# Stick-breaking attention with the queries on partitions: sigmoids and a reversed scan in place of softplus, a triangular product and a running rescale

## The chip, the cores and the metric

One Trainium2 chip, one of its cores. The metric is the device time of one execution in microseconds.

## The reference

One layer: h = RMSNorm(x) of 2048 rows x 1024, one combined projection, three groups of heads (8 stick-breaking, 4 differential, 4 cross-attention into 256 memory tokens), each gated by silu, then an output product, a norm and the residual. All in float32. The change touches the stick-breaking group alone (head width 64):

```python
z = jnp.einsum('bqhd,bkhd->bhqk', qb, k).astype(jnp.float32) * scale
strict = key_idx[None, :] < q_idx[:, None]
log_1mb = jnp.where(strict, jax.nn.log_sigmoid(-z), 0.0)
between = lax.cumsum(log_1mb, axis=3, reverse=True) - log_1mb
w = jnp.where(strict, jnp.exp(jax.nn.log_sigmoid(z) + between), 0.0)
return jnp.einsum('bhqk,bkhd->bqhd', w.astype(v.dtype), v)
```

In words: a query gives key k the weight beta_k = sigmoid(z_k) times the product of (1 - beta) over all keys between k and the query.

## The kernel before, in words

Everything is written out by hand: each engine has its own program, with semaphores between them; a wait stands in front of the instruction that needs it, and whatever the engine has behind it waits too. The stages follow one another: norm and transposes of x; V and gates of all heads (lines 541 to 578); the stick-breaking stage; memory keys and values; cross-attention beside the projections for the differential heads; differential attention (lines 754 to 830 on TensorE, L793 its transposes, L809 its values, L1639 its GpSimd subtraction); the output product. Products that need more than one pass of precision are done as fp32r pairs or triples: ScalarE writes a rounded high part, VectorE (or GpSimd) the remainder, and TensorE multiplies the parts.

The stick-breaking stage before the change has keys on partitions. A step is one block of 128 keys against a tile of 512 queries; a head has 40 steps (4 tiles; tile t has 4t + 4 key blocks, the last four of them on the diagonal with 512, 384, 256 and 128 queries left). For each step i:

- TensorE: scores z = k.q in two fp32r products (L606, L607), a bf16 mask product on the diagonal (L609);
- ScalarE: Exp of z (L977), Ln(1 + .) (L982): softplus; VectorE: min and max against z and the limit (L1335), a cast to the high part (L1338); GpSimd: the remainder (L1620);
- TensorE: minus a lower triangle of ones times high part and remainder, added onto z in PSUM (L618); ScalarE: Exp of that (L989), the weights;
- TensorE: per 128 queries weights (held) x V with a column of ones (streamed, 65 columns), fp32 (L632, two records in the profile for each product); VectorE: the accumulator of the tile times (1 minus the weights' sum), plus the new part (L1352, L1355).

TensorE's slot i issues the scores of step i, the sums of step i-3 and the values of step i-4; five PSUM banks hold z, two hold values. Beside this run the projections (L586 to L588, three products of 512 columns for each of 8 parts of the contraction) of the tiles ahead, four slots with two parts each, at the slots in `SB_PROJECT`; their evacuation into the stacked operands `sb_s`, `sb_ma`, `sb_mb` (L997 on ScalarE, L1362 and L1365 on VectorE), and the split of the next head's projection weights (L892, L1216). SP stores a tile's output and loads the next head's V. Seven heads are a hardware loop on each engine, the last is written out.

Of the kernel before, what the change touches and what calls it, by code (L numbers as in the profile page):

```python
# [30 lines left out]
F32 = mybir.dt.float32  # L31
# [4 lines left out]
ALU = mybir.AluOpType  # L36
# [21 lines left out]
Z_MAX = 44.0  # L58
# [33 lines left out]
KEYS = 8 * P  # L95
# [30 lines left out]
def build(nc, x, mem, positions, w_wide, w_narrow, w_out, g_pre, g_post, g_mem, g_subln,  # L126
          df_lambda, const_sq, const_col, out):
    ctx = ExitStack()
    with ctx:
# [17 lines left out]
        negtri = sb("negtri", [P, P], F32R)  # L147
# [17 lines left out]
        with ExitStack() as a:  # L165
            ring_r = sb("ring_r", [P, 6, TQ], F32R, a)
# [6 lines left out]
        with ExitStack() as first:  # L173
# [63 lines left out]
        hi_tmp, lo_tmp = spare[:, 0], spare[:, 1]  # L237
        X_SUM, X_SRC = 4, 5
        psf = ps[:].rearrange("p b n -> p (b n)")

# [22 lines left out]
        def col(k, u, n=1):  # L263
# [12 lines left out]
        sb_z, sb_e, sb_ln, sb_sp, sb_hi, sb_lo, sb_cum, sb_w, sb_o, sb_acc, sb_ch = (  # L276
            sem("sb_" + n) for n in ("z", "e", "ln", "sp", "hi", "lo", "cum", "w", "o", "acc", "ch"))
        sb_zero = sem("sb_zero")
        sb_v, sb_yout = [sem("sb_v0"), sem("sb_v1")], [sem("sb_yout0"), sem("sb_yout1")]
# [31 lines left out]
        def _(sp):  # L311

            for one in (ht_ps, *vg_out, sb_o, sb_acc, *sb_yout):
                sp.sem_inc(one, 1)
# [23 lines left out]
            for i in range(1, SB + 7):  # L338
# [5 lines left out]
                if i == SB + 1:  # L344
                    sp.wait_ge(h_rows, SB)
                    sp.wait_ge(ht_ps, 1 + SB)
                    sp.wait_ge(const_ok, 6)
                    sp.dma_start(red[:].bitcast(I32), positions.broadcast_to((P, S))).then_inc(pos_in, 16)
# [31 lines left out]
            def load_v(h, first, end):  # L380
                sp.dma_start(v1[:, first:end, 0:HD], v_rows[h][:, first:end, :]).then_inc(sb_v[first > 0], 16)

            def stick(h, more):
                sp.wait_ge(w_lo_ok, h * DC + (C_SB + 1) * DC)
                sp.dma_start(w_raw_n, w_narrow[h + 1]).then_inc(w_raw_in, 16)
                for t in range(NT):
                    if t == NT - 1 and more:
                        sp.wait_ge(sb_o, h * N_ST + (1 + SB_STEPS.index((NT - 1, 4, 0))))
                        load_v(h + 1, 0, 4)
                        sp.wait_ge(sb_o, h * N_ST + (1 + N_ST))  # L390
                        load_v(h + 1, 4, SB)
                    sp.wait_ge(sb_acc, 1 + h * N_ST + (SB_LAST[t] + 1))
                    sp.dma_start(y_rows[t][:, :, bass.ts(h, HD)], acc[:, t % 2]).then_inc(sb_yout[t % 2], 16)

            load_v(0, 0, 4)
            load_v(0, 4, SB)
            with sp.Fori(0, SB_H - 1) as h:
                stick(h, True)
            stick(SB_H - 1, False)


            sp.wait_ge(sb_acc, 1 + SB_H * N_ST)
# [124 lines left out]
        def _(pe):  # L527

            pe.wait_ge(const_ok, 6)
# [51 lines left out]
            def project(c, n, bank, done, part=None):  # L581
                for dc in range(DC) if part is None else range(2 * part, 2 * part + 2):
# [8 lines left out]
                if part in (None, 3):  # L591
                    mm.then_inc(done, 1)


            def sb_scores(h, i):
                t, kb, j0 = SB_STEPS[i % N_ST]
                if kb == 0:
                    n = i // N_ST * NT + t + 1
                    pe.wait_ge(sp_act, h * 12 + 3 * n)
                    pe.wait_ge(sp_dve, h * 8 + 2 * n)  # L600
                if i >= 5:
                    pe.wait_ge(sb_w, h * N_ST + (i - 4))
                z = ps[:, Z_BANK[i % 5], j0 * P:TQ]
                cols = slice(t * TQ + j0 * P, (t + 1) * TQ)
                diag = kb >= 4 * t
                pe.matmul(z, sb_s[:, kb * P:(kb + 1) * P], sb_ma[:, cols], start=True, stop=False)  # L606
                mm = pe.matmul(z, sb_s[:, kb * P:(kb + 1) * P], sb_mb[:, cols], start=False, stop=True)  # L607
                if diag:
                    mm = pe.matmul(ps[:, Z_BANK[i % 5], j0 * P:(j0 + 1) * P], ident_b[:], sb_mask[:], start=False, stop=True,  # L609
                                   skip_group_check=True)  # L610
                mm.then_inc(sb_z, 1)


            def sb_sums(h, i):
                j0 = SB_STEPS[i % N_ST][2]
                pe.wait_ge(sb_lo, h * N_ST + (i + 1))
                for part in (sp_hi, ring_r):
                    mm = pe.matmul(ps[:, Z_BANK[i % 5], j0 * P:TQ], negtri[:], part[:, i % 4, j0 * P:TQ], start=False, stop=True,  # L618
                                   skip_group_check=True)
                mm.then_inc(sb_cum, 1)  # L620


            def sb_values(h, i):
                t, kb, j0 = SB_STEPS[i % N_ST]
                if i % N_ST == 0:
                    pe.wait_ge(sb_v[0], h * 16 + (16 * (i // N_ST) + 16))
                if i == SB_STEPS.index((1, 4, 0)):
                    pe.wait_ge(sb_v[1], h * 16 + 16)
                pe.wait_ge(sb_acc, 1 + h * N_ST + max(0, i - 1))
                pe.wait_ge(sb_w, h * N_ST + (i + 1))  # L630
                for j in range(j0, 4):
                    mm = pe.matmul(ps[:, 4 + i % 2, j * (HD + 1):(j + 1) * (HD + 1)], ring[:, 4 + i % 2, j * P:(j + 1) * P],  # L632
                                   v1[:, kb, :], start=True, stop=True)
                mm.then_inc(sb_o, 1)

            pe.wait_ge(vg_ok, 8 * (N_V + N_G + 1))

            def sb_slot(h, i, more):
                for ahead, n, at in SB_PROJECT:
                    if at <= i < at + 4 and (more or not ahead):  # L640
                        if i == at:
                            k = ahead * NT + n
                            pe.wait_ge(sp_act, h * 12 + 3 * k)
                            pe.wait_ge(sp_dve, h * 8 + 2 * k)
                        project(h + (C_SB + ahead), n, 7, sp_ps, i - at)
                if more or i < N_ST:
                    sb_scores(h, i)
                if 3 <= i and (more or i < N_ST + 3):
                    sb_sums(h, i - 3)
                if 4 <= i and (more or i < N_ST + 4):  # L650
                    sb_values(h, i - 4)

# [5 lines left out]
            pe.wait_ge(sb_zero, 1)  # L658
            for i in range(SB_LEAD):
                sb_slot(0, i, True)  # L660
            with pe.Fori(0, SB_H - 1) as h:
                for i in range(SB_LEAD, SB_LEAD + N_ST):
                    sb_slot(h, i, True)
            for i in range(SB_LEAD, SB_LEAD + N_ST):
                sb_slot(SB_H - 1, i, False)
# [212 lines left out]
        def _(act):  # L878
# [93 lines left out]
            def sb_exp_z(h, i):  # L972
                j0 = SB_STEPS[i % N_ST][2]
                if i >= 4:
                    act.wait_ge(sb_cum, h * N_ST + (i - 3))
                act.wait_ge(sb_z, h * N_ST + (i + 1))
                nc.scalar.activation(ring[:, i % 4, j0 * P:], ps[:, Z_BANK[i % 5], j0 * P:], ACT.Exp).then_inc(sb_e, 1)  # L977

            def sb_log(h, i):
                j0 = SB_STEPS[i % N_ST][2]  # L980
                act.wait_ge(sb_e, h * N_ST + (i + 1))
                nc.scalar.activation(ring[:, i % 4, j0 * P:], ring[:, i % 4, j0 * P:], ACT.Ln, bias=1.0).then_inc(sb_ln, 1)  # L982

# [715 lines left out]
```

## Time and profile before

| | us |
|---|---|
| median of 3 runs | 2179.9 (2173.05 to 2181.28) |
| the profiled execution, its own time | 2183.18 |
| its span, first to last instruction | 2181.4 |
| busy: TensorE / VectorE / ScalarE / GpSimd | 1911.6 / 1336.0 / 1085.9 / 549.2 |

The busy times are sums over instructions, and TensorE's ends are modelled: two matmuls' bars overlap, so what one costs is the distance between the starts of consecutive ones. The profile's durations are those of one execution. "PE" is TensorE's matmuls, "PEld" its weight loads, "DVE" VectorE, "ACT" ScalarE, "POOL" GpSimd.

### The profile page before, as it was taken

How to read it: one execution, taken by the hardware profiler on the slowest of the kernel's cores; microseconds unless marked ns; L12 is line 12 of the kernel's file. 1: busy time of each engine (PE TensorE's matmuls, PEld its weight loads, DVE VectorE, ACT ScalarE, POOL GpSimd, SP SyncE). 2: the span in 40 equal slices, each digit the busy share in tenths (PEclk: the TensorE clock that was granted, in tenths of full speed). 3: DMA queues.
4: the chain of work that ended last, by engine and by line, in shares of the span. 5: the costliest groups of instructions: out<-in, count | busy, mean ns of one | idle time of the engine just before them, and what ended most of it. 6: DMA issues, size and time to landing. Idle time of an engine off the chain costs nothing.

```text
span 2181.4 us, 34524 instructions
## 1 busy us (share of the span) xinstructions
PE 1911.6 (88%) x11552; PEld 1608.5 (74%) x11552; DVE 1336.0 (61%) x2803; ACT 1085.9 (50%) x2406; POOL 549.2 (25%) x436
## 2 busy tenths in 40 slices
PE   6999997999999999999998689985888888858887
PEld 6999996777877778787777577764566666647776
DVE  7607885667676767676768223342778887824443
ACT  6412112666566666565757223332778787722121
POOL 0000000444444444343435000010444444410000
PEclk9999998999999999898989599997889998979999
DMA  6322221010100010000000212236304040024443
GB/s 217 91 68 63 87 96 44 6 25 5 27 5 25 5 25 7 22 7 22 7 22 9 68 54 78 78 115 147 82 15 95 15 93 5 6 94 145 141 146 107
DMA packets 121860, 129.20 MB, mean 59 GB/s; under 512 B 81936, under 2 KB 94992, under 8 KB 120464
## 3 DMA queue, kind: packets, MB, share of 16 engines
q1 hardware_dynamic: 121744, 127.86, 20.4%
q8 instruction: 47, 0.77, 0.2%
q14 instruction: 69, 0.57, 0.1%
HBM read 85.89 MB, written 41.94 MB: 59 GB/s over the span
## 4 chain that ended last, share of the span: by engine, by line
PE 61%; DVE 17%; ACT 7%; issue 7%; DMA 5%; SPq 1%; POOL 1%; DVEq 0%; ACTq 0%; POOLq 0%
PE ps L632 6%; PE ps L586 6%; PE ps L587 5%; PE ps L588 5%; PE ps L573 4%; PE ps L575 4%; PE ps L618 4%; PE ps L574 4%; DVE small L1475 3%; PE ps L809 3%; DMA gb<-gate_scr 3%; PE ps L606 3%; PE ps L767 2%; PE ps L607 2%; PE ps L793 2%
## 5 line engine op out<-in xcount | busy, mean ns | idle before, releaser
L1620 POOL TENSOR_TENSOR ring_r<-ring,sp_hi 128x512 fp32r<-128x512 f32 (+1 forms) x320 | 358.8, 1121 | 836.5 <-DVE sp_hi L1338 836.5
L632 PEld LDWEIGHTS ps<-v,ring 128*128 128x128 f32 x2176 | 303.5, 202 | 37.1 <-issue 13.3
L632 PE MATMUL ps<-v,ring 128*128 128x65 f32 x2176 | 299.7, 280 | 4.9 <-ACT ring L989 3.3
L977 ACT ACTIVATE ring<-ps 128x512 f32<-128x512 f32 (+1 forms) x320 | 170.4, 532 | 255.0 <-PE ps L607 193.7
L1639 POOL TENSOR_TENSOR p<-p 128x1024 f32<-128x1024 f32 (+4 forms) x96 | 169.6, 1776 | 247.4 <-ACT p L1124 247.4
L586 PE MATMUL ps<-ht_hi,w_hl 128*128 128x512 f32 x448 | 201.5, 450 | 29.8 <-DVE ring L1432 9.4
L573 PE MATMUL ps<-w_hl,ht_hi 128*128 128x256 f32 x768 | 212.9, 277 | 0.7 <-DVE w_hl L1216 0.6
L574 PE MATMUL ps<-w_hl,ht_hi 128*128 128x256 f32 x768 | 212.6, 277 | 0.0
L575 PE MATMUL ps<-w_hl,ht_lo 128*128 128x256 f32 x768 | 212.6, 277 | 0.0
L1335 DVE SCALAR_TENSOR_TENSOR ring<-ring,ps 128x512 f32<-128x512 f32 (+1 forms) x320 | 191.9, 600 | 30.2 <-ACT ring L982 29.1
L1475 DVE TENSOR_REDUCE small<-ps 128x1 f32<-128x1024 f32 (+4 forms) x192 | 168.7, 906 | 50.6 <-PE ps L767 25.1
L1115 ACT ACTIVATE p<-ps,small 128x1024 f32<-128x1024 f32 (+4 forms) x192 | 164.2, 862 | 67.3 <-DVE small L1479 61.8
L1352 DVE SCALAR_TENSOR_TENSOR acc<-ps,acc 128x256 f32<-128x256 f32 (+3 forms) x288 | 108.8, 378 | 141.4 <-PE ps L632 135.3
L989 ACT ACTIVATE ring<-ps 128x512 f32<-128x512 f32 (+1 forms) x320 | 170.1, 532 | 39.7 <-PE ps L618 36.8
L587 PE MATMUL ps<-ht_lo,w_hl 128*128 128x512 f32 x448 | 185.9, 415 | 0.0
L588 PE MATMUL ps<-ht_hi,w_hl 128*128 128x512 f32 x448 | 185.5, 414 | 0.0
L982 ACT ACTIVATE ring<-ring 128x512 f32<-128x512 f32 (+1 forms) x320 | 180.6, 564 | 1.6
L809 PE MATMUL ps<-at,v 128*64 128x128 f32 x1088 | 163.7, 293 | 0.0
L606 PE MATMUL ps<-sb_ma,sb_s 128*128 128x512 f32 (+1 forms) x320 | 140.6, 439 | 24.6 <-DVE sb_s L1365 22.1
L767 PE MATMUL ps<-df_k,df_q 96*128 96x512 f32 (+3 forms) x320 | 118.0, 455 | 49.2 <-ACT p L1115 30.3
L618 PE MATMUL ps<-sp_hi,negtri 128*128 128x512 f32 (+1 forms) x320 | 133.2, 416 | 31.4 <-POOL ring_r L1620 31.4
L573 PEld LDWEIGHTS ps<-w_hl,ht_hi 128*128 128x128 f32 x768 | 144.7, 188 | 1.2 <-DVE ring L1323 1.0
(179 smaller groups left out, 4003.6 us busy)
## 6 DMA issues: line engine op xcount, KB each, us to landing
w_raw<-in_w_narrow SPq DMA_DIRECT2D x18, 512.0 KB, 4.0
xb<-in_x SPq DMA_DIRECT2D x16, 512.0 KB, 4.0
gate_scr<-ring SPq DMA_DIRECT2D x64, 128.0 KB, 1.8
w_raw<-rot_scr SPq DMA_DIRECT2D x32, 256.0 KB, 3.7
qk_scr<-w_hl SPq DMA_DIRECT2D x32, 256.0 KB, 3.4
yb<-y_scr SPq DMA_DIRECT2D x16, 512.0 KB, 5.8
gb<-gate_scr SPq DMA_DIRECT2D x16, 512.0 KB, 6.6
xr<-in_x SPq DMA_DIRECT2D x16, 512.0 KB, 5.4
```

The source lines that it names most:

```text
L573: pe.matmul(dst, ht_hi[:, dc, s:s + P], w_hi(WIDE, dc), start=(dc == 0), stop=False)
L574: pe.matmul(dst, ht_hi[:, dc, s:s + P], w_lo(WIDE, dc), start=False, stop=False)
L575: mm = pe.matmul(dst, ht_lo[:, dc, s:s + P], w_hi(WIDE, dc), start=False, stop=(dc == DC - 1))
L586: pe.matmul(ps[:, bank, :], w_hi(NARROW, dc), ht_hi[:, dc, cols], start=(dc == 0), stop=False)
L587: pe.matmul(ps[:, bank, :], w_hi(NARROW, dc), ht_lo[:, dc, cols], start=False, stop=False)
L588: mm = pe.matmul(ps[:, bank, :], w_lo(NARROW, dc), ht_hi[:, dc, cols], start=False, stop=(dc == DC - 1))
L606: pe.matmul(z, sb_s[:, kb * P:(kb + 1) * P], sb_ma[:, cols], start=True, stop=False)
L618: mm = pe.matmul(ps[:, Z_BANK[i % 5], j0 * P:TQ], negtri[:], part[:, i % 4, j0 * P:TQ], start=False, stop=True, skip_group_check=True)
L632: mm = pe.matmul(ps[:, 4 + i % 2, j * (HD + 1):(j + 1) * (HD + 1)], ring[:, 4 + i % 2, j * P:(j + 1) * P], v1[:, kb, :], start=True, stop= ...
L809: mm = pe.matmul(ps[0:HD, 7, o0:o0 + P], v, at[:, G % 3, n * P:(n + 1) * P], start=(kb == 0), stop=(kb == row))
L1475: least = nc.vector.tensor_reduce(df_stat(s, (0, 2, 0, 2, 6, 6)[j] + m), df_ps(j)[:, 0:keys], AXX, ALU.min)
L1620: nc.gpsimd.tensor_tensor(ring_r[:, i % 4, j0 * P:], ring[:, i % 4, j0 * P:], sp_hi[:, i % 4, j0 * P:].bitcast(F32), ALU.subtract).then_in ...
```

## The change

Queries are now on partitions. A unit is one block of 128 queries (a row r, 0 to 15) against up to 1024 keys: rows 0 to 7 have one unit with (r + 1) x 128 keys, rows 8 to 15 have two, first the later keys (r - 7 blocks), then the older 1024. That makes 24 units a head (`SB_U`) and 192 in all, each engine's program written out over all of them. Keys of a unit go in groups of up to four blocks, the newest first (40 groups a head). For each unit i:

- TensorE: scores with the queries held and up to 512 keys streamed, two fp32r products per group (the second has 64 rows), mask on the newest block;
- ScalarE: sigmoid(-z) into `sb_x`, and sigmoid(z) into `ring`; GpSimd sets one column of `sb_x` to 1; VectorE: a reversed `tensor_tensor_scan` (times x, plus 0) along the keys in `sb_x`, which carries on from the newer unit of the same row; GpSimd: sigmoid times the scan moved by one column: the weights;
- TensorE: transposes of the weights, 128x128 each, into PSUM; ScalarE copies them to SBUF, for key blocks 0 to 3 (`SPLIT_KB`) rounded, with the remainder written by VectorE;
- TensorE: V held, weights streamed (128 columns), accumulated in one PSUM bank over all keys: for key blocks 0 to 3 V is held as [high | low] columns and weights' high and low part are streamed as fp32r, for the others V is held as [V | 0] and one fp32 product is done;
- per four rows: ScalarE copies the transposed output, TensorE turns it back with four products with `twice` (two identities stacked, which also add high and low parts), VectorE copies the result to `acc`.

```diff
+KEYS = 8 * P
+SB_UNITS = [unit for r in range(SB) for unit in
+            ([(r, KEYS, (r + 1) * P - KEYS), (r, 0, KEYS)] if r >= 8 else [(r, 0, (r + 1) * P)])]
+SPLIT_KB = 4
...
+SB_PROJECT = {2: (0, 2, 0, 2), 3: (0, 2, 2, 4), 4: (0, 2, 4, 6), 5: (0, 2, 6, 8),
+              7: (0, 3, 0, 1), 8: (0, 3, 1, 3), 10: (0, 3, 3, 5), 12: (0, 3, 5, 7), 13: (0, 3, 7, 8),
+              16: (1, 0, 0, 2), 17: (1, 0, 2, 4), 18: (1, 0, 4, 6), 19: (1, 0, 6, 8),
+              21: (1, 1, 0, 2), 22: (1, 1, 2, 5), 23: (1, 1, 5, 8)}
+SB_STACK = {6: 2, 14: 3, 20: 4, 0: 1}
+SB_SPLIT = {14: (0, 4), 15: (4, 8)}
+V_HI_AT, V_LO_AT = 10, 12
...
@@ tensor @@
-            def sb_sums(h, i):
...
+            def sb_scores(i):
...
+                if i >= 2:
+                    pe.wait_ge(sb_b, i - 1)
...
+                    pe.matmul(z[:, g * TQ:g * TQ + w], sb_ma[:, n % 2, cols], sb_s[:, kc, 0:w], start=True, stop=False)
+                    mm = pe.matmul(z[:, g * TQ:g * TQ + w], sb_mb[HD:P, n % 2, cols], sb_s[HD:P, kc, 0:w], start=False, stop=True)
...
+            def sb_turn(G):
...
+                pe.wait_ge(sb_w, i + 1)
+                bank_free(event)
...
+                    mm = pe.transpose(ps[:, 4 + event % 2, b * P:(b + 1) * P], w[:, at:at + P], ident[:])
...
+            def sb_values(G):
...
+                pe.wait_ge(sb_hi, G + 1)
+                if kb0 < SPLIT_KB:
+                    pe.wait_ge(sb_lo, SB_LO[G + 1])
...
+                    if kb0 < SPLIT_KB:
+                        v = sb_va[:, h % 2, kb, :]
+                        pe.matmul(dst, v, sb_at_hl[:, 0, cols], start=begin, stop=False)
+                        mm = pe.matmul(dst, v, sb_at_hl[:, 1, cols], start=False, stop=end)
+                    else:
+                        v = sb_va[:, h % 2, kb, :].bitcast(F32) if kb < 8 else sb_vb[:, kb - 8, :]
+                        mm = pe.matmul(dst, v, sb_at[:, G % 2, cols], start=begin, stop=end)
...
+            for i in range(SB_N + 4):
+                sb_scores(i)
+                for G in sb_groups(i - 3)[-1:]:
+                    sb_values(G)
+                for G in sb_groups(i - 2)[:1]:
+                    sb_turn(G)
+                sb_project(i)
+                for G in sb_groups(i - 2)[1:]:
+                    sb_turn(G)
+                    sb_values(G - 1)
+                if i - 3 in SB_LAST_UNIT:
+                    sb_turn_back(SB_LAST_UNIT.index(i - 3))
@@ scalar @@
+            def sb_sigmoids(i, part):
...
+                if part == 0:
+                    if i >= 2:
+                        act.wait_ge(sb_w, i - 1)
+                        act.wait_ge(sb_left, i)
+                    act.wait_ge(sb_s_ok, i + 1)
+                    nc.scalar.activation(sb_x[:, i % 2, 0:keys], sb_z(i, keys), ACT.Sigmoid, scale=-1.0).then_inc(sb_stay, 1)
+                else:
...
+                    nc.scalar.activation(sb_beta(i, keys), sb_z(i, keys), ACT.Sigmoid).then_inc(sb_b, 1)
...
+            act.preload_act_table_set("sigmoid_and_others")
...
+            for i in range(SB_N + 4):
+                h, u = divmod(i, SB_U)
+                sb_sigmoids(i, 0)
+                if i - 3 in SB_LAST_UNIT:
+                    sb_take_rows(SB_LAST_UNIT.index(i - 3))
+                for G in sb_groups(i - 2)[:1]:
+                    sb_out(G)
+                sb_sigmoids(i, 1)
+                for G in sb_groups(i - 2)[1:]:
+                    sb_out(G)
+                if u in SB_STACK and h < SB_H and 2 <= h * NT + SB_STACK[u] < N_TILES:
+                    sb_stack_hi(h * NT + SB_STACK[u])
...
@@ vector @@
+            def sb_scan(i):
...
+                x = sb_x[:, i % 2, 0:keys + 1][:, ::-1]
+                nc.vector.tensor_tensor_scan(x, x, nought.broadcast_to((P, keys + 1)), 1.0 if newest else sb_x[:, (i - 1) % 2, 0:1],
+                                             ALU.mult, ALU.add).then_inc(sb_left, 1)
...
+            for i in range(SB_N + 4):
+                h, u = divmod(i, SB_U)
+                sb_scan(i)
+                for G in sb_groups(i - 2):
+                    sb_rest(G)
+                if i - 3 in SB_LAST_UNIT:
+                    sb_rows(SB_LAST_UNIT.index(i - 3))
...
@@ gpsimd @@
+            for i in range(SB_N):
...
+                pool.wait_ge(sb_left, i + 1)
+                pool.wait_ge(sb_b, i + 1)
+                b = sb_beta(i, keys)
+                pool.sem_inc(pool_go, 1)
+                nc.gpsimd.tensor_tensor(b, b, sb_x[:, i % 2, 1:keys + 1], ALU.mult).then_inc(sb_w, 1)
+                sb_end(i + 2)
```

`SB_PROJECT` reads: at unit u of a head, parts begin to end of the projection of tile n, of this head (0) or the next (1); a slice is a range of parts, each of three 512-column products. `sb_rest` is VectorE's subtraction that writes the remainder of a group of key blocks 0 to 3. V of the next head is loaded a head ahead (blocks 0 to 7 have two buffers), its late half when the last units of the head have been through.

## Rows read from the trace of the kernel before

**Rows 1.** The page: busy time, and two rows of its slices.
```profile
PE 1911.6 (88%) x11552; PEld 1608.5 (74%) x11552; DVE 1336.0 (61%) x2803; ACT 1085.9 (50%) x2406; POOL 549.2 (25%) x436
...
PE   6999997999999999999998689985888888858887
...
PEclk9999998999999999898989599997889998979999
```

**Rows 2.** Windows: the whole stage, one head, its two stretches of low clock.
```profile
core 0: us, PE busy (x) PEld busy (x) DVE busy (x) ACT busy (x) POOL busy (x), PEclk, DMA share, GB/s
371.36:1197.50 826.14, 760.69 (x4305) 646.52 (x4303) 577.02 (x1372) 527.20 (x1117) 358.79 (x320) 0.93 0.06 14
...
577.16:681.61 104.45, 97.06 (x546) 82.33 (x546) 72.28 (x172) 66.15 (x142) 44.83 (x40) 0.92 0.06 15
...
583.40:590.20 6.80, 6.50 (x20) 5.64 (x21) 3.85 (x12) 2.63 (x7) 2.20 (x4) 0.50 0.48 105
...
607.40:617.50 10.10, 8.95 (x30) 7.89 (x31) 5.91 (x15) 2.99 (x6) 3.36 (x4) 0.50 0.00 0
```

**Rows 3.** Waits in the stage: total us, times, longest.
```profile
ACT ring L977 <- PE ps L607: 193.7, 137, 4.1
...
PEld ps L618 <- POOL ring_r L1620: 40.6, 40, 4.5
```

**Rows 4.** Timeline of TensorE in the stage: start, us, line, operation.
```profile
578.02 0.34 PE L618 MATMUL ps<-ring_r,negtri 128*128 128x384 f32 x1
578.19 1.00 PE L632 MATMUL ps<-v,ring 128*128 128x65 f32 x8
579.00 0.42 PE L606 MATMUL ps<-sb_ma,sb_s 128*128 128x384 f32 x1
...
579.44 0.23 PE L609 MATMUL ps<-sb_mask,ident_b 128*128 128x128 bf16 x1
579.48 0.36 PE L618 MATMUL ps<-sp_hi,negtri 128*128 128x256 f32 x1
579.68 0.28 PE L618 MATMUL ps<-ring_r,negtri 128*128 128x256 f32 x1
579.80 0.78 PE L632 MATMUL ps<-v,ring 128*128 128x65 f32 x6
580.39 0.37 PE L606 MATMUL ps<-sb_ma,sb_s 128*128 128x256 f32 x1
...
592.37 0.40 PE L587 MATMUL ps<-ht_lo,w_hl 128*128 128x512 f32 x1
592.60 0.39 PE L588 MATMUL ps<-ht_hi,w_hl 128*128 128x512 f32 x1
```

**Rows 5.** Timeline of TensorE in the differential stage: transposes and values.
```profile
1640.46 0.60 PE L793 MATMUL ps<-ident,p 128*128 128x128 f32 x4
1640.99 1.09 PE L809 MATMUL ps<-at,v 128*64 128x128 f32 x8
1643.62 0.50 PE L793 MATMUL ps<-ident,p 128*128 128x128 f32 x3
...
1645.93 0.87 PE L809 MATMUL ps<-at,v 128*64 128x128 f32 x6
```

**Rows 6.** Groups by line and shape, whole kernel: busy us, mean ns, idle before.
```profile
L1639 POOL TENSOR_TENSOR p<-p 128x1024 f32<-128x1024 f32 x40 | 94.9, 2372 | 163.7 <-ACT p L1124 163.7
L1115 ACT ACTIVATE p<-ps,small 128x1024 f32<-128x1024 f32 x80 | 88.9, 1112 | 66.4 <-DVE small L1479 61.8 <-DVE small L1475 3.3 <-PE ps L793 1.3
L1475 DVE TENSOR_REDUCE small<-ps 128x1 f32<-128x1024 f32 x80 | 96.9, 1218 | 31.1 <-PE ps L767 25.1 <-PE ps L770 4.0 <-ACT p L1124 1.7
L1320 DVE RECIPROCAL ring<-ring 128x512 f32<-128x512 f32 x32 | 107.3, 3353 | 1.1
L1259 DVE TENSOR_TENSOR ht_lo<-ps,ht_hi 128x512 fp32r<-128x512 f32 x32 | 20.5, 681 | 3.5 <-ACT ht_hi L911 3.5
L1134 ACT ACTIVATE at<-ps 128x512 f32<-128x512 f32 x32 | 19.1, 595 | 6.3 <-PE ps L793 6.2
```

More of the change, by code:

```diff
@@ L311, in _ @@
         def _(sp):
-            for one in (ht_ps, *vg_out, sb_o, sb_acc, *sb_yout):
+            for one in (ht_ps, *vg_out, *sb_yout):
                 sp.sem_inc(one, 1)
@@ L578, in _, with project @@
                     mm.then_inc(vg_ps, 1)
-            def project(c, n, bank, done, part=None):
-                for dc in range(DC) if part is None else range(2 * part, 2 * part + 2):
+            def project(c, n, bank, done, begin=0, end=DC):
+                for dc in range(begin, end):
                     if n == 0:
@@ L590, in project @@
                         mm.then_inc(w_free, 1)
-                if part in (None, 3):
+                if end == DC:
                     mm.then_inc(done, 1)
[L595 to L611, printed above, removed]
@@ L636, in _ @@
-            pe.wait_ge(vg_ok, 8 * (N_V + N_G + 1))
[L638 to L651, printed above, removed]
+            def sb_scores(i):
+                if i >= SB_N:
+                    return
+                h, row, first, keys = sb_unit(i)
+                n = row // 4
+                if row % 4 == 0 and first + keys == (row + 1) * P:
+                    pe.wait_ge(sp_act, 3 * (h * NT + n + 1))
+                    pe.wait_ge(sp_dve, 2 * (h * NT + n + 1))
+                if i >= 2:
+                    pe.wait_ge(sb_b, i - 1)
+                cols = slice(row % 4 * P, (row % 4 + 1) * P)
+                z = sb_z(i, keys)
+                for g in range(-(-keys // TQ)):
+                    w = min(TQ, keys - g * TQ)
+                    kc = sb_chunk(h, first // TQ + g)
+                    pe.matmul(z[:, g * TQ:g * TQ + w], sb_ma[:, n % 2, cols], sb_s[:, kc, 0:w], start=True, stop=False)
+                    mm = pe.matmul(z[:, g * TQ:g * TQ + w], sb_mb[HD:P, n % 2, cols], sb_s[HD:P, kc, 0:w], start=False, stop=True)
+                if first + keys == (row + 1) * P:
+                    mm = pe.matmul(z[:, keys - P:keys], sb_mask[:], ident_b[:], start=False, stop=True, skip_group_check=True)
+                mm.then_inc(sb_s_ok, 1)
@@ new lines, in sb_turn_back, with sb_project @@
+            def sb_turn_back(tile):
+                event = sb_back(tile)
+                pe.wait_ge(sb_take, tile + 1)
+                bank_free(event)
+                for j in range(4):
+                    mm = pe.matmul(ps[:, 4 + event % 2, j * HD:(j + 1) * HD], sb_ots[:, j * P:(j + 1) * P], twice[:],
+                                   start=True, stop=True)
+                mm.then_inc(sb_t, 1)
+            def sb_project(i):
+                h, u = divmod(i, SB_U)
+                if u in SB_PROJECT and h < SB_H:
+                    ahead, n, begin, end = SB_PROJECT[u]
+                    if h + ahead < SB_H:
+                        if begin == 0:
+                            pe.wait_ge(sp_act, 3 * ((h + ahead) * NT + n))
+                            pe.wait_ge(sp_dve, 2 * ((h + ahead) * NT + n))
+                        project(C_SB + h + ahead, n, 7, sp_ps, begin, end)
@@ new lines, in sb_out @@
+            def sb_out(G):
+                _, kb, n = SB_GROUPS[G]
+                event = sb_event(G)
+                act.wait_ge(sb_t, event + 1)
+                if kb < SPLIT_KB:
+                    last = max((g for g in range(G) if SB_GROUPS[g][1] < SPLIT_KB), default=-1)
+                else:
+                    last = G - 2
+                if last >= 0:
+                    act.wait_ge(sb_o, last + 1)
+                dst = sb_at_hl[:, 0, 0:n * P] if kb < SPLIT_KB else sb_at[:, G % 2, 0:n * P]
+                nc.scalar.activation(dst, ps[:, 4 + event % 2, 0:n * P], ACT.Copy).then_inc(sb_hi, 1)
@@ L1368, in sb_slot @@
[L1368 to L1377 removed]
+            def sb_scan(i):
+                if i >= SB_N:
+                    return
+                _, row, first, keys = sb_unit(i)
+                dve.wait_ge(sb_stay, i + 1)
+                dve.wait_ge(sb_one, i + 1)
+                newest = first + keys == (row + 1) * P
+                if not newest:
+                    dve.wait_ge(sb_left, i)
+                x = sb_x[:, i % 2, 0:keys + 1][:, ::-1]
+                nc.vector.tensor_tensor_scan(x, x, nought.broadcast_to((P, keys + 1)), 1.0 if newest else sb_x[:, (i - 1) % 2, 0:1],
+                                             ALU.mult, ALU.add).then_inc(sb_left, 1)
```

355 lines of the change are left out of this document (186 added, 169 removed).

## The prediction

> **What bounds the kernel now.** I read the page first: TensorE is busy 88% of the span, far above any other engine, and its row of slices sits at 9 wherever the stick-breaking stage runs, while the granted clock there is mostly 9, not 10, tenths [rows 1]. The windows cut by stage say more: from the first score to the last addition the stage takes 826.1 us, 38% of the kernel; one head of it takes 104.45 us with TensorE busy for 97.06, so it idles 7.4 us a head, and VectorE, ScalarE and GpSimd have 30 to 60 us to spare [rows 2]. Twice a head the granted clock is 0.50, the lower level of 1.2 GHz, for 6.8 and 10.1 us [rows 2]. The list of waits names the idle time: TensorE (its weight loads) waits for the GpSimd subtraction, ScalarE for scores [rows 3]. So the stage is TensorE's, with a rest of waits and a low clock.
>
> What TensorE pays per instruction is the distance of starts, since its ends are modelled: at the high clock 0.23 us for 512 columns, 0.17 for 384, 0.12 for 256, and 0.11 for each of the two records of an fp32 value product, which streams only 65 columns (eight in 0.81, six in 0.59) [rows 4]. A head holds 28 full steps and four each of 384, 256 and 128 columns. Scores: 28 x 0.46 + 4 x 2 x (0.17 + 0.12 + 0.11) = 16.1 us; masks 16 x 0.04 = 0.6; sums as the scores, 16.1; values 136 blocks x 2 x 0.11 = 29.9; projections 96 x 0.23 = 22.1. Sum 84.8 us. The other 19.6 of 104.4: 7.4 idle, up to 8.5 from 16.9 us at half clock, the rest weight loads laid bare after waits (two 256-column starts lie 0.20 apart at one place and 0.12 at the next [rows 4]).
>
> **The change, part by part, for one head.** It goes away: the two sum products, -16.1; Exp, Ln, second Exp; the min/max and cast on VectorE; the GpSimd subtraction; the running multiply-add of the accumulator. Scores and masks keep their count and widths, only their operands swap sides: 0.
>
> Transposes: 136 of 128x128. The differential stage has such ones: four take 0.53 us until the next kind starts, and four are 0.10 longer than three, so 0.11 each [rows 5]: +15.0.
>
> Values: the 78 blocks from key block 4 on are one fp32 product streaming 128 columns. The nearest rows stream as much past 64 held columns: eight records 1.09 us, six 0.87, 0.11 a record [rows 5]; with 128 held columns a record costs 0.11 too while it streams 65 [rows 4]. I take 0.11; were load and stream to add up, 0.22 is the upper end. The 58 oldest blocks become two fp32r products of 128 columns, each with its own load of the same held weights, again 0.11 each. 78 x 2 + 58 x 2 = 272 records, 29.9 us: as before, 0. The pairs buy TensorE no time.
>
> Turning back: four tiles x four fp32 products of two records: 16 x 2 x 0.11 = +3.5. Projections, stacks and weight splits stay. TensorE's own work: -16.1 + 15.0 + 3.5 = +2.4, to 87.2 us a head; +19 us in all.
>
> **The waits.** For a unit of 1024 keys the chain from its score is: first sigmoid, scan, multiply, transpose. A 1024-column activation from PSUM is 1.11 us (with its accumulator; I take 1.03, as there is none here), the GpSimd pass 2.37 [rows 6]; that Sigmoid costs what Exp does is assumed, 1.0 to 1.3. No row has a scan. One VectorE pass of 1024 is 1.22 us; the slowest operation, reciprocal, is 3.35 for 512, so 6.7 [rows 6]. Each column needs the product and the sum of the column before, so I take two passes less one start, 2.2; ends 1.2 and 6.7. The Trainium skill ("DVE: opcode table, instruction layouts, handler registers and perf-mode slots", section Datapath and trigger behaviour) says that the built-in tensor_tensor_scan runs at half throughput; by it the scan would be an estimated 2.2 us as well, by a single pass 1.2. No row here shows which.
>
> Chain: 1.03 + 2.2 + 2.37 + handoffs 0.4 = 6.0 us, and as x has two buffers it is also the least time between units of equal parity. TensorE has from 5.6 us (row 8: nine blocks) to 11.3 us (row 15) of work per pair of units, so this alone hides, within half a us.
>
> What does not hide is an order on VectorE: it issues the scan of unit i before the hi|lo remainders of unit i-2. TensorE needs the last remainder for the values it does right after the scores of unit i+1. From the end of the scores of a 1024 unit that remainder is ready after 1.03 + 2.2 + 0.68 (the 128x512 subtraction from PSUM [rows 6]) + 0.5 of handoffs = 4.4 us. In that time TensorE has, between the scores of i and those values: row 8: 2.9 us, row 9: 2.4, row 10: 3.4 (one projection slice), row 11: 3.1; from row 12 on 4.6 and more, as projection slices fill it. Among the single units row 7: 2.9, row 6: 2.6 against 4.0, row 5: 3.4 against 3.6. Idle: 1.5 + 2.0 + 1.0 + 1.3 + 1.5 + 1.4 + 0.2 = 8.9 us a head. On ScalarE the copy of a finished tile (0.60 for 512 columns [rows 6]) now stands four times a head ahead of the transposed weights' copy, and waits itself for values: 4 x 0.6 = 2.4; the stack copies, three in one piece where they were spread over two slots, some 0.7. Idle 12.0 instead of 7.4: +4.6, or +37 us for eight heads. The low clock and bare loads I leave at today's 12.2 us a head, since the share of work is alike (87.2 of about 111; 84.8 of 104.4).
>
> Ends: in the last head rows 12 to 14 have no projection slices: +2.5. The tail after the last score has a scan, a multiply, a transpose, a copy, values and the turn back where a short step was: +3 beyond the work counted. Two table loads, mostly under other waits: +1. SP's queue: the v loads and y stores wait for events long past when they are reached; V for the next head is loaded a head early, and row 8 needs its late half some 30 us after its load is free: 0. POOL's memsets (one column) and V remainders ride in 50 idle us a head: 0.
>
> Sum: 2183.2 (the profiled execution's own time) + 19 + 37 + 6.5 = 2245.7. That execution is 3.3 us over the median of the runs, so against the median **2242 us**.
>
> **Rivals.** (a) *The scan is one pass.* The remainders come 1.0 us sooner, the 8.9 shrinks to about 2.3, idle to 5.4: +19 - 16 + 5 = +8, **2188 us**, within 2165 to 2215. For it: a min and a max share one pass today. Against: there no column waits for another.
> (b) *Faster.* The old chain had three short steps of 1.8 us as cover; the new one has two units of up to 4 us. If idle falls to 4 us a head and the loss to the low clock halves to 4.2, a head changes by +2.4 - 3.4 - 4.3 = -5.3: **2138 us**. It decides in VectorE's queue: if the remainder is there before TensorE reaches the last values in rows 6 to 11 (idle under 3 us a head there), this holds. For it: both drops of the clock today lie in the short first steps; against: the listed order.
> (c) *VectorE and GpSimd get in each other's way.* Scan and multiply both read two SBUF operands all the time. If they take turns, pairs of rows 8 to 11 cost 5.5 to 7.2 us and each remainder comes up to 2.2 us later: some +10 us a head, **2320 us**. GpSimd's 2.37 us fell beside PSUM-reading VectorE work, so the rows say nothing. The Trainium skill ("GPSIMD Engine Reference", section Specifications) names contention with VectorE instructions that have two SBUF inputs; no run yet shows it.
> (d) *128 held fp32 columns don't overlap with a 128-column stream*, 0.22 a record: 156 x 0.11 = +17 a head, about **2375 us**; against it the transposes, which hold 128 columns at 0.11 [rows 5].
> That the change doesn't do what it says: the hi|lo pairs are the part where that can be, and they are priced at 0.
>
> **Numbers.** A measurement of this kernel can tell about 0.5%, 11 us, from no change. Chances: forecast 0.50 (2205 to 2275), (a) 0.22, (b) 0.15, (c) 0.09, (d) 0.04. Range 2150 to 2305: it leaves out most of (b), half of (c) and all of (d), about 0.2. Faster: 0.15 of (b), 0.04 of (a), 0.01 of the forecast = 0.20; same: 0.09 of (a), 0.03 of the forecast = 0.12; slower 0.68.
>
> **What would show it.** The stage should last some 885 us, a head 111; transposes 0.11 apart, value records 0.11; a scan of 1025 columns near 2.2 us; TensorE's longest waits on VectorE's remainder, 8 to 9 us a head, in rows 5 to 11; GpSimd's multiply at 2.4. A scan of 1.2 us gives (a), a multiply well over 2.4 with scans beside it gives (c), value records at 0.2 give (d). A stage under 800 us, or no waits on the remainder, would prove the main step wrong.

## The result, and the profile after

| | before | after |
|---|---|---|
| median of the runs | 2178.9 us (4 runs) | 2279.7 us (4 runs, 2268.6 to 2282.0) |
| ratio | 1 | 1.0457, 95% interval 1.0416 to 1.0497 |
| the profiled execution, its own time | 2183.18 | 2281.12 |

The kernel is slower by 101 us. The forecast was 2242, range 2150 to 2305: the direction and the range held, but of the loss 62 us were forecast. The page of the changed kernel answers to [rows 1] (busy times, then the granted clock in 40 slices):

```profile
PE 2015.7 (88%) x12256; PEld 1626.6 (71%) x12256; DVE 1283.8 (56%) x1911; ACT 1079.8 (47%) x2192; POOL 497.5 (22%) x508
...
PEclk9999997999999999999999869999698998979999
```

TensorE's busy time grew by 104 us, more than the kernel. VectorE, ScalarE and GpSimd all do less. The windows, as in [rows 2], for the whole stage (first score to last copy into `acc`), one head, and that head's one stretch of low clock:

```profile
372.80:1297.20 924.40, 859.91 (x5010) 660.15 (x5008) 519.16 (x478) 519.10 (x902) 306.65 (x392) 0.97 0.06 13
601.56:717.60 116.04, 108.59 (x633) 83.64 (x633) 65.05 (x60) 64.99 (x114) 38.33 (x50) 0.97 0.06 14
670.40:677.20 6.80, 6.18 (x21) 4.91 (x20) 4.17 (x6) 1.90 (x3) 3.51 (x4) 0.50 0.01 2
```

The stage grew from 826.1 to 924.4 us, and that is the whole difference. A head takes 116.0 us for 104.5. TensorE's idle time in it has not moved (7.45 us for 7.4), and the granted clock is better than before: 0.97 for 0.92, with 6.8 us at 1.2 GHz instead of 16.9. So the time went into instructions, not into waits. The timeline of TensorE says which (as [rows 4]: start, us, line, operation):

```profile
655.04 0.39 PE L640 MATMUL ps<-ht_lo,w_hl 128*128 128x512 f32 x1
655.27 0.39 PE L641 MATMUL ps<-ht_hi,w_hl 128*128 128x512 f32 x1
655.50 0.40 PE L663 MATMUL ps<-sb_s,sb_ma 128*128 128x512 f32 x1
655.82 0.49 PE L664 MATMUL ps<-sb_s,sb_mb 64*128 64x512 f32 x1
656.25 0.50 PE L663 MATMUL ps<-sb_s,sb_ma 128*128 128x512 f32 x1
656.68 0.50 PE L664 MATMUL ps<-sb_s,sb_mb 64*128 64x512 f32 x1
657.11 0.71 PE L718 MATMUL ps<-sb_at,w_raw 128*128 128x128 f32 x4
...
692.24 0.60 PE L689 MATMUL ps<-ident,ring 128*128 128x128 f32 x4
692.67 1.06 PE L718 MATMUL ps<-sb_at,w_hl 128*128 128x128 f32 x8
693.49 0.48 PE L663 MATMUL ps<-sb_s,sb_ma 128*128 128x512 f32 x1
```

The projections start 0.23 us apart, as before; four transposes take 0.43 us and eight value records 0.82, as forecast. The score products, as wide, start 0.32 and then 0.43 apart. The weight loads in the same stretch show why:

```profile
655.27 0.19 PEld L663 LDWEIGHTS ps<-sb_s,sb_ma 128*128 128x128 f32 x1
655.82 0.18 PEld L664 LDWEIGHTS ps<-sb_s,sb_mb 64*128 64x128 f32 x1 [0.36 <-issue]
656.24 0.19 PEld L663 LDWEIGHTS ps<-sb_s,sb_ma 128*128 128x128 f32 x1 [0.24 <-issue]
656.68 0.18 PEld L664 LDWEIGHTS ps<-sb_s,sb_mb 64*128 64x128 f32 x1 [0.25 <-issue]
```

L663's first load begins at 655.27, at the start of the product ahead of it, and lies under it. L664's load, of 64 rows, begins only at 655.82, when its own product does, 0.32 us after L663's start; the full-row load behind it is not taken ahead either. In the kernel before, both score products had 128 rows; [rows 4] show the first, and this is the second, from the groups by shape of the kernel before:

```profile
L607 PE MATMUL ps<-sb_mb,sb_s 128*128 128x512 f32 x224 | 95.3, 426 | 0.0
```

The change reads the second from rows 64 to 127 of `sb_mb` and `sb_s`. Adding the distances from each score product's start to the next start over one head gives 10.9 + 9.7 = 20.6 us before (L606, L607) and 15.1 + 15.8 = 30.9 after (L663, L664): +10.3 us, 82 us for eight heads. These distances hold whatever wait or low clock falls into them, so the 82 is rough; experiment 1 gives what the rows cost net.

The trace of the kernel before already had this delay, outside the changed stage. In the cross-attention stage, a 64-row product (L725) comes behind a projection product of 128 rows and 512 columns 22 times, and each time its load is not taken ahead: load and product start together, 0.32 to 0.33 us after the start of that product. One of the places, TensorE and then the load:

```profile
1297.89 0.39 PE L588 MATMUL ps<-ht_hi,w_hl 128*128 128x512 f32 x1
1298.21 0.39 PE L725 MATMUL ps<-km_hi,qm_hi 64*128 64x256 f32 x2
...
1298.21 0.19 PEld L725 LDWEIGHTS ps<-km_hi,qm_hi 64*128 64x128 f32 x2 [0.36 <-issue]
```

Waits in the stage (total us, times, longest), as [rows 3]:

```profile
PEld ps L664 <- issue: 67.4, 256, 0.7
PEld ps L718 <- ACT sb_at L1091: 37.7, 53, 2.1
PEld ps L663 <- issue: 31.4, 128, 0.4
...
PE ps L714 <- DVE sb_at_hl L1461: 23.5, 41, 1.1
```

Two of these rows are loads held up by nothing that the profile shows ("issue"): the late loads above. The wait for VectorE's remainder, forecast at 8.9 us a head, is 23.5 us in the stage, 2.9 a head. The groups by shape (busy us, mean ns), as [rows 6]:

```profile
L1453 DVE TENSOR_TENSOR_SCAN sb_x<-sb_x,small 128x1025 f32<-128x1025 f32 x80 | 187.2, 2340 | 157.7 <-ACT sb_x L1074 157.2
...
L1748 POOL TENSOR_TENSOR ring<-ring,sb_x 128x1024 f32<-128x1024 f32 x80 | 159.8, 1997 | 341.2 <-DVE sb_x L1453 337.0 <-ACT ring L1078 4.2
...
L1074 ACT ACTIVATE sb_x<-ps 128x1024 f32<-128x1024 f32 x80 | 81.9, 1024 | 123.2 <-PE ps L664 103.2 <-PE ps L666 18.3 <-POOL ring L1748 1.5
...
L1461 DVE TENSOR_TENSOR sb_at_hl<-ps,sb_at_hl 128x512 fp32r<-128x512 f32 x104 | 71.3, 685 | 46.0 <-ACT sb_at_hl L1091 44.3
```

Last, VectorE and GpSimd where a short scan follows a long unit (timeline):

```profile
601.84 0.43 DVE L1453 TENSOR_TENSOR_SCAN sb_x<-sb_x,small 128x129 f32<-128x129 f32 x1 [0.44 <-ACT sb_x L1074]
...
633.60 1.85 DVE L1453 TENSOR_TENSOR_SCAN sb_x<-sb_x,small 128x129 f32<-128x129 f32 x1
...
633.17 2.00 POOL L1748 TENSOR_TENSOR ring<-ring,sb_x 128x1024 f32<-128x1024 f32 x1 [3.32 <-DVE sb_x L1453]
```

A scan of 129 columns takes 0.43 us at the start of the head. Behind a unit of 1024 keys it takes 1.85 and ends 0.28 us after GpSimd's multiply. Once, at the start of the stage, the order is the other way round, a multiply that starts while a scan runs:

```profile
376.55 1.01 DVE L1453 TENSOR_TENSOR_SCAN sb_x<-sb_x,small 128x129 f32<-128x129 f32 x2
...
377.19 0.58 POOL L1748 TENSOR_TENSOR ring<-ring,sb_x 128x128 f32<-128x128 f32 x1 [0.73 <-DVE sb_x L1453]
```

The second of these two scans (257 columns) takes 0.67 us (0.69 elsewhere); the multiply of 128 columns takes 0.58 instead of 0.41 and ends 0.20 us after the scan.

### The profile page after: what moved, and what is told of

Same layout as the page of the kernel before. It is cut to its first block, busy times and chain, and to the rows that moved or that the text cites. A ratio compares the mean times of both kernels' runs of the same rounds, so it can differ in the third digit from the quotient of the medians.

```text
span 2279.3 us, 33305 instructions
## 1 busy us (share of the span) xinstructions
PE 2015.7 (88%) x12256; PEld 1626.6 (71%) x12256; DVE 1283.8 (56%) x1911; ACT 1079.8 (47%) x2192; POOL 497.5 (22%) x508
## 4 chain that ended last, share of the span: by engine, by line
PE 63%; DVE 17%; ACT 8%; DMA 5%; issue 5%; SPq 1%; POOL 1%; ACTq 0%; DVEq 0%; POOLq 0%
PE ps L639 5%; PE ps L640 5%; PE ps L641 5%; PE ps L718 4%; PE ps L664 4%; PE ps L626 4%; PE ps L627 4%; PE ps L628 4%; DVE small L1582 4%; DVE sb_x L1453 3%; PE ps L689 3%; PE ps L663 3%; PE ps L902 3%; DMA gb<-gate_scr 3%; PE ps L714 3%
## 5 line engine op out<-in xcount | busy, mean ns | idle before, releaser
L1453 DVE TENSOR_TENSOR_SCAN sb_x<-sb_x,small 128x129 f32<-128x129 f32 (+3 forms) x192 | 363.3, 1893 | 265.3 <-ACT sb_x L1074 262.2
L1748 POOL TENSOR_TENSOR ring<-ring,sb_x 128x128 f32<-128x128 f32 (+3 forms) x192 | 282.3, 1470 | 575.9 <-DVE sb_x L1453 513.2
L1074 ACT ACTIVATE sb_x<-ps 128x128 f32<-128x128 f32 (+3 forms) x192 | 149.0, 776 | 257.1 <-PE ps L666 125.0
L639 PE MATMUL ps<-ht_hi,w_hl 128*128 128x512 f32 x448 | 196.9, 440 | 33.0 <-DVE sb_s L1475 11.1
L689 PE MATMUL ps<-ident,ring 128*128 128x128 f32 x1088 | 167.9, 280 | 1.0 <-POOL ring L1748 1.0
L664 PE MATMUL ps<-sb_s,sb_mb 64*128 64x512 f32 (+2 forms) x320 | 149.4, 467 | 0.0
L1078 ACT ACTIVATE ring<-ps 128x128 f32<-128x128 f32 (+3 forms) x192 | 148.5, 774 | 0.0
L1091 ACT ACTIVATE sb_at<-ps 128x128 f32<-128x128 f32 (+2 forms) x192 | 99.1, 516 | 98.5 <-PE ps L689 96.1
L626 PEld LDWEIGHTS ps<-w_hl,ht_hi 128*128 128x128 f32 x768 | 144.7, 188 | 1.0 <-issue 0.5
L663 PE MATMUL ps<-sb_s,sb_ma 128*128 128x512 f32 (+2 forms) x320 | 143.6, 449 | 1.6 <-ACT ring L1078 1.6
L628 PEld LDWEIGHTS ps<-w_hl,ht_lo 128*128 128x128 f32 x768 | 144.7, 188 | 0.0
L627 PEld LDWEIGHTS ps<-w_hl,ht_hi 128*128 128x128 f32 x768 | 144.7, 188 | 0.0
```

Source lines behind the costliest of these rows:

```text
L626: pe.matmul(dst, ht_hi[:, dc, s:s + P], w_hi(WIDE, dc), start=(dc == 0), stop=False)
L627: pe.matmul(dst, ht_hi[:, dc, s:s + P], w_lo(WIDE, dc), start=False, stop=False)
L628: mm = pe.matmul(dst, ht_lo[:, dc, s:s + P], w_hi(WIDE, dc), start=False, stop=(dc == DC - 1))
L639: pe.matmul(ps[:, bank, :], w_hi(NARROW, dc), ht_hi[:, dc, cols], start=(dc == 0), stop=False)
L664: mm = pe.matmul(z[:, g * TQ:g * TQ + w], sb_mb[HD:P, n % 2, cols], sb_s[HD:P, kc, 0:w], start=False, stop=True)
L689: mm = pe.transpose(ps[:, 4 + event % 2, b * P:(b + 1) * P], w[:, at:at + P], ident[:])
```

## The experiments

Two questions: is it the 64 rows (theory) or something that came with the new chain (rivals: waits behind scan and multiply, the hi|lo pairs)? And which of the smaller terms are real?

**1. All 128 rows, alone.** The second score product reads all rows; the rows that it now reads besides hold zeros.

```diff
...
-pe.matmul(z[...], sb_mb[HD:P, n % 2, cols], sb_s[HD:P, kc, 0:w], start=False, stop=True)
+pe.matmul(z[...], sb_mb[:, n % 2, cols], sb_s[:, kc, 0:w], start=False, stop=True)
...
+nc.vector.memset(sb_mb[0:HD, :, :].bitcast(F32), 0.0).then_inc(sb_zero, 1)
```

> Edit: the changed kernel, but the second score product uses all 128 rows again, with the upper 64 rows of the held operand set to zero, as the kernel before had them; same result. Theory (the 64-row product is slow): in the changed kernel the weights of the 64-row product are loaded only 0.33 us after the start of the product before it, when that has streamed, so 512-column score products start 0.41 to 0.42 us apart instead of 0.23. With 128 rows they should start 0.23 apart again: the two score lines fall from 30.9 to about 21 us a head, about 10 us x 8 = 82 us less, of which waits on the remainder give back some: 2195 to 2225 us. Rival (the score products are late for another reason, the switch of operands or z's banks): starts stay at 0.4, time within 10 us of 2280.

Measured: 2199.9 us (6 runs), ratio to the kernel before 1.0079 (1.0053 to 1.0106). That is 80 us less than the change. TensorE's timeline of it:

```profile
569.38 0.48 PE L663 MATMUL ps<-sb_s,sb_ma 128*128 128x512 f32 x1
569.70 0.39 PE L664 MATMUL ps<-sb_s,sb_mb 128*128 128x512 f32 x1
569.93 0.40 PE L663 MATMUL ps<-sb_s,sb_ma 128*128 128x512 f32 x1
570.16 0.39 PE L664 MATMUL ps<-sb_s,sb_mb 128*128 128x512 f32 x1
570.39 0.23 PE L666 MATMUL ps<-ident_b,sb_mask 128*128 128x128 bf16 x1
```

0.23 us apart again, but for the first pair (0.32); the score products take 18.3 us in the head below. The waits of its stage, and one head as a window (its heads take 104.5 to 107.1 us):

```profile
PE ps L714 <- DVE sb_at_hl L1461: 37.1, 54, 1.7
PE ps L718 <- ACT sb_at L1091: 35.9, 52, 2.6
```

```profile
688.71:793.60 104.89, 93.87 (x634) 82.21 (x633) 66.02 (x61) 64.79 (x113) 38.35 (x49) 0.98 0.07 16
```

Twice the rows cost nothing, and the waits on the remainder grew from 23.5 to 37.1 us: the slow scores had covered them.

**2. 64 rows in the kernel before, alone.** The opposite edit, with nothing else of the change.

```diff
-mm = pe.matmul(z, sb_s[:, kb * P:(kb + 1) * P], sb_mb[:, cols], start=False, stop=True)
+mm = pe.matmul(z, sb_s[HD:P, kb * P:(kb + 1) * P], sb_mb[HD:P, cols], start=False, stop=True)
```

> Edit: the kernel before, with its second score product cut to the 64 rows that are not zero, as the changed kernel has it; same result. Theory: it pays the same price, 0.1 to 0.2 us more on each side of 320 products, 8 to 12 us a head: 2240 to 2275 us, starts of score products 0.4 apart. Rival: no effect, 2180 us within 10.

Measured: 2264.2 us (4 runs), ratio 1.0372 (1.0328 to 1.0417), +82 us, from one slice. Its timeline:

```profile
591.35 0.47 PE L606 MATMUL ps<-sb_ma,sb_s 128*128 128x512 f32 x1
591.75 0.49 PE L607 MATMUL ps<-sb_mb,sb_s 64*128 64x512 f32 x1
592.17 0.50 PE L618 MATMUL ps<-sp_hi,negtri 128*128 128x512 f32 x1
592.51 0.39 PE L618 MATMUL ps<-ring_r,negtri 128*128 128x512 f32 x1
```

The full-row product behind the 64-row one is late as well (0.42 to L618, then 0.34). So the cost belongs to 64-row products among 128-row ones, and not to the new layout.

**3. The other half of the rows.** It puts the 64 rows at 0 to 63 instead of 64 to 127, to tell the number of rows from their place; the low part of q is left out of the scores.

```diff
-sb_mb[HD:P, n % 2, cols], sb_s[HD:P, kc, 0:w]
+sb_mb[0:HD, n % 2, cols], sb_s[0:HD, kc, 0:w]
...
+nc.vector.memset(sb_mb[0:HD, :, :].bitcast(F32), 0.0).then_inc(sb_zero, 1)
```

> Edit: the changed kernel with the second score product over rows 0 to 63 instead of 64 to 127 (these hold zeros and the low part of k, so the low part of q is left out of the scores). One look: is it the number of rows or where they lie? Theory (number of rows: any product whose rows differ from the one before it bares its weight load): score starts stay 0.41 to 0.42 us apart, time 2265 to 2295 us. Rival (only the upper half is slow): starts near 0.23, time near 2200.

A single run: 2284.5 us, and

```profile
645.99 0.47 PE L663 MATMUL ps<-sb_s,sb_ma 128*128 128x512 f32 x1
646.40 0.50 PE L664 MATMUL ps<-sb_s,sb_mb 64*128 64x512 f32 x1
646.83 0.50 PE L663 MATMUL ps<-sb_s,sb_ma 128*128 128x512 f32 x1
```

0.41 and 0.43 us: the place does not matter.

Is every load of fewer than 128 rows late? The trace of the kernel before says no. In its differential stage the score products have 96 rows, among transposes of 128:

```profile
1673.53 0.73 PE L767 MATMUL ps<-df_k,df_q 96*128 96x512 f32 x2
1674.09 0.38 PE L793 MATMUL ps<-ident,p 128*128 128x128 f32 x2
...
1673.86 0.48 PEld L793 LDWEIGHTS ps<-ident,p 128*128 128x128 f32 x3
```

The 128-row load begins at 1673.86, where the second 96-row product starts, and the transpose starts 0.23 us after that product. The delay is shown for 64 rows among 128, and 96 among 128 go without it. And in the cross-attention, 64-row loads behind 64-row products go ahead too (L726 behind L725, 256 columns: the load begins 0.12 us before its product).

**4. No pairs.** `SPLIT_KB = 0`: every value block is one fp32 product; V's split, the rounding of the weights and the remainders fall away with it.

```diff
-SPLIT_KB = 4
+SPLIT_KB = 0
...
```

> Edit: the changed kernel without the hi|lo pairs: all key blocks as one fp32 product with V held beside zeros, no remainder on VectorE, no rounding of V. Theory of the prediction (a pair costs what one fp32 product costs, the remainder only adds waits): value lines keep 0.11 us a record, the waits on the remainder (23.5 us in the profile) and some of the stage's other waits go: 2250 to 2270 us. Rival (the pairs save TensorE time): slower than 2285. Rival (the remainder is fully covered): within 8 us of 2280.

Measured: 2245.3 us (4 runs), ratio 1.0281 (1.0231 to 1.0332), 34 us less than the change. The head's 272 value records, summed as above, take 32.8 us; in the change the 156 of L718 and the 116 of L714 and L715 take 17.7 + 14.2 = 31.9. The pairs are no cheaper for TensorE. What went is the time between the mask product and the values behind it, which holds the wait for the remainder: 4.8 us a head before this edit, 1.1 after it, 30 us in eight heads.

**5. Both.** Experiments 1 and 4 together: 128 rows and no pairs.

> Edit: both repairs on the changed kernel: the second score product over 128 rows, no hi|lo pairs. Result as the reference's, another rounding. Theory (two separate costs): in the run with 128 rows TensorE still waits 37.1 us for the remainder and the pair lines are no cheaper than fp32 products, so the 34 us that leaving out the pairs gave on the slow scores come again, or somewhat more as less now covers the waits: 2145 to 2175 us, which is faster than the kernel before (2183). Rival (scan, multiply and copies are the next wall, so that the gains don't add): 2185 to 2200 us.

Measured: 2147.5 us (4 runs), ratio 0.9867 (0.9821 to 0.9913): faster than the kernel before by 1.3%, clear of the noise but small. One head of it, as a window:

```profile
565.16:663.72 98.56, 91.68 (x635) 80.87 (x634) 58.09 (x44) 64.42 (x113) 38.10 (x49) 1.00 0.07 17
```

Together the two edits save 132 us, where singly they save 80 and 34. The surplus of 18 us is at the edge of what the medians can tell: by the ratios to the kernel before, which was measured anew beside each group of runs, it is 8, uncertain by some 18. The traces support part of it. The interval behind the mask is 6.9 us a head in experiment 1 and 1.3 here, 5.5 for removing the pairs, where it was 3.7 in experiment 4: the wait that slow scores cover. And TensorE's time at 1.2 GHz in the stage is 55 us in the change, 51 in experiment 1, 61 in experiment 4 and 17 here; half of such time is lost, by estimate, so this run has some 20 us from the clock that the other two edits do not explain. What raised it was not tested.

**6. A short multiply.** GpSimd multiplies 128 columns of each unit instead of all; the other weights stay unmultiplied, so the result is not the reference's. It tests whether scan and multiply get in each other's way.

```diff
-nc.gpsimd.tensor_tensor(b, b, sb_x[:, i % 2, 1:keys + 1], ALU.mult)
+nc.gpsimd.tensor_tensor(b[:, 0:P], b[:, 0:P], sb_x[:, i % 2, 1:P + 1], ALU.mult)
```

> Edit: the changed kernel, with GpSimd multiplying only the first 128 columns of each unit (the weights of the others stay sigmoids). One look. The short scans of rows 8 to 11 (129, 257, 385, 513 columns) last 1.84, 1.81, 2.36 and 2.12 us, while scans of the same widths in rows 0 to 3 last 0.43, 0.69, 0.96 and 1.23. Theory (VectorE's scan waits out a GpSimd multiply that is under way): with multiplies of 0.41 us the four fall to within 0.4 us of 0.43, 0.69, 0.96 and 1.23. Rival (they are long for another reason, such as where in the unit order they stand): they keep 1.8 to 2.4 us.

A single run: 2264.8 us. VectorE and GpSimd at the place shown above:

```profile
631.67 0.42 DVE L1453 TENSOR_TENSOR_SCAN sb_x<-sb_x,small 128x129 f32<-128x129 f32 x1
...
631.24 0.41 POOL L1748 TENSOR_TENSOR ring<-ring,sb_x 128x128 f32<-128x128 f32 x1 [4.69 <-DVE sb_x L1453]
```

The scan is back from 1.85 to 0.42 us, and so are its like: the median over the heads of the scans of 257, 385 and 513 columns that follow a long unit falls from 1.81, 2.36 and 2.12 us to 0.69, 0.96 and 1.23. The contention is real. But TensorE waits for the remainder as long as before:

```profile
PE ps L714 <- DVE sb_at_hl L1461: 23.5, 41, 1.1
```

The single run is 15 us under the change's median, but the trace does not put that down to the contention: a head takes 116.0 us as in the change, and of the 16 us between the two profiled executions 10 lie behind the stage, where the edit changes nothing, and 6 in its first and last head. Where these come from stays open.

**7. The multiply on VectorE,** behind its scan, on top of experiment 5. No scan meets a GpSimd multiply any more; VectorE has 80 more multiplies of 1024 columns to do (1.23 us each), among others.

```diff
+dve.wait_ge(sb_left, i + 1)
+dve.wait_ge(sb_b, i + 1)
+b = sb_beta(i, keys)
+nc.vector.tensor_tensor(b, b, sb_x[:, i % 2, 1:keys + 1], ALU.mult).then_inc(sb_w, 1)
...
-nc.gpsimd.tensor_tensor(b, b, sb_x[:, i % 2, 1:keys + 1], ALU.mult).then_inc(sb_w, 1)
```

> Edit: as the run before it, and the multiply of sigmoid and scan moves from GpSimd to VectorE, right behind the scan. Theory (scans of rows 8 to 11 wait for the GpSimd multiply under way, 1.8 to 2.4 us where 0.4 to 1.2 would do; the multiply is 2.0 us on GpSimd and some 1.1 us on VectorE): short scans fall to 0.43 to 1.23 us, the chain is 0.9 us shorter a unit; VectorE rises to about 45 + 20 us a head of 100 and stays under TensorE. 0 to 30 us faster than the run before it: 2120 to 2170 us. Rival (VectorE, which now also waits for the second sigmoid before each multiply, starts the next scan late): slower than the run before it by 5 to 40 us.

Measured: 2144.3 us (4 runs), ratio 0.9839 (0.9798 to 0.9880), and the same stretch of the span as in experiment 5

```profile
565.16:663.72 98.56, 91.69 (x627) 81.06 (x626) 69.38 (x69) 63.42 (x111) 2.36 (x24) 0.98 0.07 17
```

VectorE is busy 11 us more in it and GpSimd all but idle. From the second head's start to the eighth's a head takes 99.0 us on average in both experiments, and the medians are 3 us apart, less than the noise. The scans did get shorter: the median of those of 129 columns behind a long unit is 0.42 us here, 2.10 in experiment 5. Who multiplies, and whether it contends, does not show in the time: TensorE is the bound.

## Why the prediction was right, and where it was not

The head, by the prediction's own split: 87.2 of work + 12.0 of waits + 12.2 of low clock and bare loads = 111.4. Measured: 116.0, of which 7.45 idle.

- **"Scores and masks keep their count and widths, only their operands swap sides: 0."** This step failed. Count and width are kept; the number of rows is not, and it costs 10.3 us a head by the distances, 82 us, and 80 net in experiment 1. The description of the change says that the second product has 64 rows, and no row of before shows such a product in the stage; I looked at columns alone. The trace of before had the price in the cross-attention, where 64-row products start 0.32 us behind 128-row ones of 512 columns.
- **Transposes 0.11, value records 0.11, pairs buy nothing.** Right, a little high: four transposes take 0.43 us, eight value records 0.82, so 0.10 to 0.11 each. The lines of before gave the same (eight in 0.81 us is 0.10 each); the 272 value records would be 27.2 instead of 29.9 us by it, before and after alike. Experiment 4 shows the pairs without gain. Rival (d), 0.22 a record, is out.
- **Scan of 2.2 us, between ends of 1.2 and 6.7.** Measured 2.34 for 1025 columns, and 0.43, 0.96 and 2.03 for 129, 385 and 897: 2.1 ns a column. Rival (a), one pass, is out. By the rule of half throughput that was quoted (the Trainium skill, "DVE: opcode table, instruction layouts, handler registers and perf-mode slots", section Datapath and trigger behaviour) the trace agrees.
- **Multiply 2.37, sigmoid 1.03, remainder 0.68.** Measured 2.00, 1.02, 0.69.
- **The waits, 7.4 to 12.0.** Idle time stayed at 7.45, since the slow scores gave VectorE more time. With the scores at full pace the step was nearly right: a head of experiment 1 is 104.89 us with TensorE busy for 93.87, 11.0 idle, of the 12.0 forecast. Within it the remainder has 4.6 us a head (37.1 in eight) for 8.9, the ScalarE copies, priced at 2.4, have 4.5 (35.9 in eight), and the waits for the stacked operands 2.3 (18.4 in eight), where 0.7 was priced. So the place was right, as 22.5 of the 23.5 us after the change lie in rows 5 and 7 to 10, where the remainder comes right behind a scan in VectorE's queue; its size was half of what was forecast, and the total is near because the two other terms were too small.
- **Low clock and bare loads left at 12.2.** After the change 116.0 - 7.45 - 87.2 - 10.3 = 11.1 is left for them, by the same split: near. But the stretch at 1.2 GHz shrank from 16.9 us a head to 6.8 (in the stage from 123 us to 55), as rival (b) had it, whose other half, idle time of 4 us a head, did not come. With the scores at full pace, in experiment 1, 104.9 - 11.0 - 87.2 = 6.7 is left. That is 5.5 us a head or 44 in all, about what the forecast lies above experiment 1 (2242 against 2200); its longer heads (107.1 us) have less. What keeps the clock up was not tested.
- **Rival (c), contention.** The mechanism is there, and its price on the path is not: heads of 116.0 us with and without it (experiment 6), 99.0 and 99.0 (experiment 7).

Summed over eight heads: 82 us of slow scores not seen, 37 us of waits forecast that they hid, 9 us of low clock and bare loads too many; 62 + 82 - 37 - 9 = 98, against the 98 by which the profiled executions differ. The 9 is what the other terms leave of the measured head, so that the sum closes is no proof of its terms; the ends, forecast at 6.5 us, leave about 5. The range held by luck in part: with the 82 us added and nothing taken off, the forecast would have been 2324, above the range. With its rows evened out the change costs 0.8%, without the pairs as well it gains 1.3%.

## What to carry to other kernels

When a product is rewritten, compare all its dimensions with those of its neighbours in TensorE's order, rows too, and look for such a product in the whole trace, not in the stage alone: filling 64 rows up with zeros to 128 was worth 80 us of 2280 here, since the load then lies under the product before. Count an operand pair by records and loads before splitting: a pair of fp32r products with a load each cost as much as the one fp32 product with its two records, and brought a remainder with it that TensorE waited for. Ask of every wait what covers it, since a slow instruction hides others: with the scores at full pace the waits on the remainder grew from 23.5 to 37.1 us.

## What the runs showed of the hardware

- A 128-column weight load of 64 rows between loads of 128 rows is not taken ahead of the product that runs, nor is the full load behind it: 0.41 to 0.43 us between starts of 512-column products where 0.23 is usual (after, experiments 2 and 3), in either half of the rows. The Trainium skill ("TensorE: Matmul & The Clock Gate", section The mechanism) says of packed tiles that a weight load overlaps with running products only where its row group differs. For these full-size tiles that does not hold: loads of the same 128 rows overlapped, and so did 128-row loads behind 96-row products (0.23 us, kernel before).
- A VectorE scan and a GpSimd multiply, each with two SBUF operands, do not share: whichever starts second waits. The scan of 129 columns took 1.85 us instead of 0.43 and ended 0.28 us after the multiply, whose duration (2.00) stayed what it was; where the scan was first, it kept its 0.67 us and the multiply of 128 columns took 0.58 instead of 0.41. In experiments 4 and 5 a multiply of 1024 columns that starts under VectorE's split of the projection weights, a subtraction of two SBUF operands, takes 2.44 us instead of 2.00. The Trainium skill ("GPSIMD Engine Reference", section Specifications) names this contention.
- GpSimd's multiply of 128x1024 took 2.00 us where its subtraction, in the differential stage, took 2.37 [rows 6]. Why was not tested.
